# Pooling values multiplied once per block, by 144 columns, with the overlap added in f32

### What is the reference?

```python
POOL_WINDOWS = (2, 4, 8, 16)            # one per group of 128 channels
def multiscale_pool(p, w_mix, ch_scale):
    cs = cumulative sum of p over the tokens, with a leading 0
    for g, w in enumerate(POOL_WINDOWS):
        lo = cs at max(t + 1 - w, 0)
        cnt = min(t + 1, w)
        pooled[g] = (cs[t + 1] - lo) / cnt - p[t]     # channels of group g
    mixed = einsum('bsgc,gcd->bsgd', pooled, w_mix)
    return mixed * ch_scale

def token_mix(h, ...):
    q, k, v, pin = split(h @ w_in)                    # 512, 128, 128, 512 columns
    a = sliding_window_sink_attention(q, k, v, sinks) # window 128
    return concat([a, multiscale_pool(pin)]) @ w_out
```

### What was edited?

Each group's values of block n are multiplied once, by a matrix of 144 columns: 128 for the block's own rows, and 16 for what they add to the first 16 rows of block n + 1. The result takes 288 columns in each of two banks. ScalarE copies columns 16 to 127 to `pool_v` as before and the last 16 of each group to a small f32 buffer, `tail_v`; VectorE adds the buffer of the block before to the first 16 columns (`ptail`) and writes them to `pool_v`. `mix_out` waits for both. `pools(-1)` makes the tail of the block ahead of the first one, with 16 columns alone.

```diff
-    amat_d = din("amat", [128, 12 * 128], BF16)
+    amat_d = din("amat", [128, 8 * 144], BF16)
...
+        def pooled(b):
+
+            return ps[:, b:b + 2, 0:288].rearrange("p a (c q) -> p a c q", c=2)
...
-        amat = W[:, 20 * PG:20 * PG + 1536].rearrange("p (s n) -> p s n", n=128)
+
+        amat = W[:, 20 * PG:20 * PG + 1152].rearrange("p (s n) -> p s n", n=144)
+        tail_v = [W[:, 20 * PG + 1152 + i * 128:20 * PG + 1280 + i * 128].bitcast(F32) for i in range(2)]
...
+            def pools(n):
+
+                b2 = take(2)
+                spot["pool", n] = b2
+                if n < 0:
+                    e.wait_ge(*at("mix_ld", "masks"))
+                    e.wait_ge(*at("vcopy", 0))
+                for g in range(4):
+                    lo = 128 if n < 0 else 0
+                    ins = e.matmul(ps[:, b2 + g // 2, g % 2 * 144 + lo:g % 2 * 144 + 144], lhsT=vp[:, (n + 1) % 6, 128 + g * 128:256 + g * 128],
+                                   rhs=amat[:, g + (4 if n == 0 else 0), lo:144], start=True, stop=True)
+                ins.then_inc(*up("pools", n))
+                bank.give(b2, 2, ("ptail", n), ("tcopy", n)) if n >= 0 else bank.give(b2, 2, ("tcopy", n))
...
-                b2 = take(1)
-                spot["pool", n] = b2
-                if n == 0:
-                    e.wait_ge(*at("mix_ld", "masks"))
-                a0 = 8 if n == 0 else 4
-                for g in range(4):
-                    e.matmul(ps[:, b2, g * 128:(g + 1) * 128], lhsT=vp[:, sp_, 128 + g * 128:256 + g * 128], rhs=amat[:, g, :], start=True, stop=False)
-                    ins = e.matmul(ps[:, b2, g * 128:(g + 1) * 128], lhsT=vp[:, sc_, 128 + g * 128:256 + g * 128], rhs=amat[:, a0 + g, :],
-                                   start=False, stop=True)
-                ins.then_inc(*up("pools", n))
-                bank.give(b2, 1, ("pcopy", n))
+                pools(n)
                 bank.give(b, 2, ("attn", n))
 
             def mix_out(n):
                 b = take(2)
                 spot["out", n] = b
                 e.wait_ge(*at("pcopy", n))
+                e.wait_ge(*at("ptail", n))
                 e.wait_ge(*at("attn", n))
...
                 elif (b, h) == (0, 1):
                     proj_qk(0, 0)
                     proj_qk(0, 1)
+                    pools(-1)
...
+            def tails(n):
+
+                b2 = spot.get(("pool", n), 0)
+                e.wait_ge(*at("pools", n))
+                if n >= 1:
+                    e.wait_ge(*at("ptail", n - 1))
+                e.activation(out=tail_v[n % 2].rearrange("p (a c q) -> p a c q", a=2, c=2), in_=pooled(b2)[:, :, :, 128:144],
+                             func=AF.Copy).then_inc(*up("tcopy", n))
+
             def attend(n):
                 b2 = spot.get(("pool", n), 0)
                 e.wait_ge(*at("pools", n))
                 if n >= 2:
                     e.wait_ge(*at("mixed", n - 2))
-                e.activation(out=pool_v[n % 2].rearrange("p c q -> p (c q)"), in_=ps[:, b2, :], func=AF.Copy).then_inc(*up("pcopy", n))
+                e.activation(out=pool_v[n % 2].rearrange("p (a c) q -> p a c q", a=2)[:, :, :, 16:128], in_=pooled(b2)[:, :, :, 16:128],
+                             func=AF.Copy).then_inc(*up("pcopy", n))
+                tails(n)
                 e.wait_ge(*at("den", n))
...
                 elif (b, h) == (0, 1):
                     qk(0, 0)
                     qk(0, 1)
+                    tails(-1)
...
+            def ptail(n):
+                b2 = spot.get(("pool", n), 0)
+                e.wait_ge(*at("tcopy", n))
+                if n >= 2:
+                    e.wait_ge(*at("mixed", n - 2))
+                e.tensor_tensor(out=pool_v[n % 2].rearrange("p (a c) q -> p a c q", a=2)[:, :, :, 0:16], in0=pooled(b2)[:, :, :, 0:16],
+                                in1=tail_v[(n - 1) % 2].rearrange("p (a c q) -> p a c q", a=2, c=2), op=ALU.add).then_inc(*up("ptail", n))
...
                 denom(0)
+                ptail(0)
                 attn(0)
...
                     if n:
                         mix_centre(n - 1)
                     if n + 1 < NOWN:
+                        ptail(n + 1)
                         attn(n + 1)
...
                     elif i == 20:
-                        e.wait_ge(*at("pools", 31))
+                        e.wait_ge(*at("ptail", 31))
...
-        am = np.concatenate([gen[0], gen[1], gen[1] if half else first], axis=0)
-        m["amat"] = np.ascontiguousarray(am.transpose(1, 0, 2)).reshape(128, 12 * 128).astype(bf)
+        after = gen[0][:, :, 0:16]
+        am = np.concatenate([np.concatenate([gen[1], after], axis=2), np.concatenate([gen[1] if half else first, after], axis=2)], axis=0)
+        m["amat"] = np.ascontiguousarray(am.transpose(1, 0, 2)).reshape(128, 8 * 144).astype(bf)
```

### What does the profiler show before the change?

One profiled execution on the slowest core, in us unless ns is written; L12 is line 12 of the kernel. 1 busy time (PEld: TensorE's weight loads), 2 busy tenths in 40 slices (PEclk: granted clock), 3 DMA queues, 4 the chain that ended last, 5 costly groups with the idle time before them and its releaser, 6 DMA issues.

```text
span 2301.0 us, 30888 instructions; the slowest of 8 cores (2292.6 to 2301.0 us)
## 1 busy us (share of the span) xinstructions
PE 2202.0 (96%) x10900; PEld 1033.2 (45%) x10900; DVE 1316.7 (57%) x2025; ACT 582.8 (25%) x883; POOL 388.1 (17%) x448
## 2 busy tenths in 40 slices
PE   2989999999999999998999997999999999999997
PEld 1434444444444555553444443444444444444443
DVE  4316876767675876546678764545454545454514
ACT  4114111111111111145676661111111111111110
POOL 4004311111110110002443442101010101010101
PEclk9999999999999999999999998999999999999998
DMA  9994433434342434635975566222121213121300
GB/s 247 188 178 156 132 128 112 134 104 142 97 142 80 164 115 138 161 91 138 240 190 162 147 151 169 71 77 78 69 78 69 83 65 87 60 87 60 105 1 37
DMA packets 124823, 272.33 MB, mean 118 GB/s; under 512 B 10432, under 2 KB 58688, under 8 KB 124544
## 3 DMA queue, kind: packets, MB, share of 16 engines
q1 hardware_dynamic: 86640, 157.55, 23.4%
q0 software_dynamic: 29392, 97.79, 16.7%
q10 hardware_dynamic: 8640, 15.02, 1.8%
HBM read 232.04 MB, written 75.51 MB: 134 GB/s over the span
## 4 chain that ended last, share of the span: by engine, by line
PE 88%; DMA 3%; DVE 3%; issue 3%; POOL 1%; ACT 1%; SPq 1%; DVEq 0%; ACTq 0%; POOLq 0%
PE ps L311 49%; PE ps L318 26%; PE ps L405 4%; PE ps L336 3%; PE ps L345 3%; DMA t_W<-adaT 1%; DVE t_stt L745 1%; PE ps L374 1%; DMA scr_x<-t_xs 1%; PE ps L361 1%; PE ps L379 1%; SPq L1216 0%; DMA scr_n<-t_xs 0%; DMA t_xs<-x_c 0%; PE ps L388 0%
## 5 line engine op out<-in xcount | busy, mean ns | idle before, releaser
L311 PE MATMUL ps<-t_hT,t_W 128*128 128x512 bf16 (+1 forms) x5968 | 1241.4, 370 | 19.5 <-DVE t_aT L741 19.5
L311 PEld LDWEIGHTS ps<-t_hT,t_W 128*128 128x128 bf16 x5968 | 584.3, 98 | 673.6 <-issue 31.3
L318 PE MATMUL ps<-t_W,t_aT 128*128 128x512 bf16 x2860 | 623.0, 380 | 7.7 <-DVE t_aT L741 7.7
L741 DVE TENSOR_TENSOR t_aT<-ps,t_sg 128x512 bf16<-128x512 f32 (+1 forms) x374 | 248.0, 664 | 559.5 <-ACT t_sg L532 559.4
L532 ACT ACTIVATE t_sg<-ps 128x512 bf16<-128x512 f32 (+1 forms) x374 | 216.0, 578 | 1307.5 <-PE ps L311 1212.3
L318 PEld LDWEIGHTS ps<-t_W,t_aT 128*128 128x128 bf16 x2860 | 280.2, 98 | 346.2 <-issue 10.9
L1050 POOL TENSOR_TENSOR t_rs<-t_rs,t_mhalf 128x1 f32<-128x1 f32 x187 | 165.4, 884 | 1432.8 <-DVE t_rs L752 1432.1
L745 DVE BATCH_NORM_STATS2 t_stt<-t_xs 128x6 f32<-128x512 f32 x366 | 234.4, 682 | 47.3 <-DMA t_xs<-x_c 19.0
L985 DVE TENSOR_TENSOR ps<-ps,t_gate 128x512 f32<-128x512 f32 x122 | 84.8, 695 | 194.1 <-PE ps L318 194.1
L538 ACT ACTIVATE t_hT<-t_hT,t_msc 128x512 bf16<-128x512 bf16 (+1 forms) x124 | 86.5, 780 | 146.5 <-DMA t_hT<-scr_n 146.5
L405 PE MATMUL ps<-t_W,t_aT 128*128 128x512 bf16 x512 | 115.7, 379 | 0.0
(11 more groups left out here) (125 smaller groups left out, 1066.2 us busy)
## 6 DMA issues: line engine op xcount, KB each, us to landing
t_xs<-scr_x SPq DMA_DIRECT2D x92, 512.0 KB, 4.6
scr_x<-t_xs POOLq DMA_DIRECT2D x65, 512.0 KB, 3.1
t_xs<-x_c SPq DMA_DIRECT2D x57, 512.0 KB, 4.4
t_xs<-adaT SPq DMA_DIRECT2D x48, 512.0 KB, 4.3
t_W<-wgu POOLq DMA_DIRECT2D x44, 512.0 KB, 11.4
out_c<-t_xs POOLq DMA_DIRECT2D x32, 512.0 KB, 3.0
scr_n<-t_xs ACTq DMA_DIRECT2D x53, 256.0 KB, 2.0
t_hT<-scr_n SPq DMA_DIRECT2D x52, 256.0 KB, 6.0
```

Source lines behind the costliest of these rows:

```text
L311: ins = e.matmul(ps[:, b + gu, 0:T], lhsT=W[:, o:o + 128], rhs=H[0][:, 0:T // 32, kc, :], start=(kc == 0), stop=(kc == 7))
L318: ins = e.matmul(ps[:, k, :], lhsT=aT[:, fc, b * 128:(b + 1) * 128], rhs=W[:, o:o + 512], start=(fc == 0), stop=(fc == NFC - 1))
L741: e.tensor_tensor(out=aT[:, fc, 0:T], in0=ps[:, b + 1, 0:T], in1=sgt[:, fc % 2, 0:T], op=ALU.mult).then_inc(*up("act", (f, t, fc)))
```

### How fast was the old version?

| | |
|---|---|
| time, median of 3 runs | 2634.78 us (2457.42 to 2731.78) |
| profiled execution, its own time | 2302.57 us |
| its span (core 5, the slowest) | 2301.0 us |
| spans of all cores | 2292.6 to 2301.0 us |
| granted TensorE clock, mean by core | 0.986 to 0.992 |
| PE busy | 2202.0 us (96%) |
| VectorE (DVE) busy | 1316.7 us (57%) |
| ScalarE (ACT) busy | 582.8 us (25%) |
| GpSimd (POOL) busy | 388.1 us (17%) |
| chain that ended last | PE 88%, DMA 3%, DVE 3%, issue 3% |

### What was expected?

TensorE was taken to bound the mixer, busy 88.14 of 90 us. Terms -6.4 + 7.6 gave about 1 us on a 2301 us span, nothing measurable; the forecast was 2620 us, between 2450 and 2720, from unprofiled runs.

### Faster or slower?

New time over old: 1.0037, so close to no change.

The changed kernel took 2313.14 us in the median of 8 runs (2310.25 to 2564.94), the kernel before 2486.78 us in the median of its 8 (2303.38 to 2731.78). In some executions one die runs at a lower granted clock and the whole takes longer; with those left out on both sides the ratio is 1.0037, 95% interval 1.0021 to 1.0053: 8.5 us slower on 2304 us.

A forecast was written before the change was run, and what follows sets the result against it.

The forecast's parts named there:

- The level: Whole kernel: predicted 2620 us, between 2450 and 2720, the range set by unprofiled runs of before scattering from 2457 to 2732.
- the strongest way to slower: Mixer: the bank wait occurs at every block and VectorE's lateness feeds itself, 32 times 1.9 us or 61 us, giving 2680.
- The place: Output projection at n = 12, 16, 20, 24 waits for VectorE's addition in the next block's pooling pair; early tiles lose nothing.
- The waits' size: Output projection in 4 blocks: TensorE stalls some 1.9 us each behind centring and addition, 7.6 us more.
- The gain, 6.4 us: Mixer pooling: half the matmuls removed, 0.46 us a block becomes about 0.26, 0.20 us less, 32 times.
- The added work: Mixer: 64-wide copy on idle ScalarE; 64-wide VectorE addition mostly fits the attention product's 0.42 us wait for ScalarE.

### Why the prediction missed the time and got the place right

The main cause, shown by experiment: the pooling result needs two banks now, and the pair is only free once VectorE has done the tail addition, which stands behind 1.27 us of centring in its queue. In the first block of each of seven tiles the output projection is handed exactly this pair; in four of them the pair comes free too late, and TensorE idles 9.3 to 9.4 us. Putting the second q column of a tile into the bank that k had left, with all work of the change kept, took these waits away and brought the mixer, from the first to the last output projection, from 342.5 us to 329.6 to 331.4 us (333.5 us before the change). With the tail addition issued ahead of the centring the waits halved, and the mixer took 334.9 to 336.7 us. A wait for the centring in those four blocks of the kernel before, with no other change, lengthened the mixer by 7.5 us and the whole kernel by a ratio of 1.0034. The change itself measured 1.0037; that the two are so near is chance, as the change has longer waits and slower matmuls behind them but also shorter pooling.

Point by point:

- **The level, 2620 us, between 2450 and 2720: wrong, and this is the step that failed.** I took the forecast and its range from three unprofiled runs of the kernel before, which scatter from 2457 to 2732 us. The profiled execution's own 2302.57 us stood in the same table, and all its cores agreed within 8.4 us. That was the level of the kernel: 33 of 40 later executions of the kernel before took 2301.6 to 2308.2 us, and the changed kernel took 2313.14 us. The change was forecast at +1.2 us (-6.4 + 7.6) and measured at +8.5 us; none of the sizes I weighed, not even the 61 us of the strongest way to slower, reaches a range that begins 147 us above the profiled execution.
- **The place: right.** The prediction named the output projection of n = 12, 16, 20 and 24, waiting for VectorE's addition in the pair of the next block's pooling, and no wait in the early tiles. The trace after has these four and no other. The way to slower that was named, such a wait in all 32 blocks, did not occur.
- **The waits' size: too small.** I took 1.9 us each, 7.6 us: 1.53 us to the end of the centring and 0.37 us for all that follows. The waits are 2.25, 2.25, 2.60 and 2.25 us, and the steps from one output projection to the next grew by 2.4 to 2.8 us (11.97 to 14.38 us at n = 16), 10.0 us in sum. From the end of the centring to the matmul it is 0.71 us: the addition ends at 1221.36 and the matmul starts at 1221.93, 0.57 us later. These 0.57 us are TensorE's own queue. Five wait instructions stand between, the freed bank's first, some 0.1 us apart.
- **The clock: not in the sum at all.** After two of the four waits, on each of the eight cores, the 16 matmuls took 5.0 to 5.3 us instead of 3.62. On core 3 the two steps behind them took 10.53 and 10.31 us instead of 8.89, 3.1 us in the two.
- **The gain, 6.4 us: too large.** An ordinary step did shrink by 0.20 us (9.98 to 9.78), as worked out, but only 21 of the 31 steps did, 4.2 us. With half the pooling matmuls left out and nothing added, the mixer gained 4.9 us, in 22 steps. The four steps into the first block of a middle tile were 11.98 us with and without those matmuls. Before the change VectorE is busy 11.21 of 11.95 us there, so it seems to set the pace, not TensorE. The Trainium skill, "TensorE: Matmul & The Clock Gate", section "Wait — 56ns, not 53.3ns?", gives about 56 ns between matmuls of 128 columns; the trace has 0.46 us for eight, 57 ns, and agrees.
- **The added work: hidden, right.** ScalarE's second copy took 0.22 us in a stretch where it idled 3 us, VectorE's addition 0.22 us. With the bank changed, the complete change was left 3.4 us below before (330.1 us in the median of the cores, against 333.5) where the halved matmuls alone gave 4.9 us. Of the 1.5 us between, some 0.5 us are the wider matmuls (9.78 us a step instead of 9.76), and 0.4 to 2.1 us, by core, lie in the two steps behind blocks 20 and 24, where on core 1 TensorE waits 1.8 us for ScalarE's copy of a q column. That wait comes with the new bank, not with the added work.

The balance for core 3, all against the kernel before: 4.2 us less in 21 steps, 10.0 us more in the four with a wait and 3.1 us more behind two of them make 8.9 us; the mixer took 342.5 us instead of 333.7 us, 8.8 us more.

Open: the part from the last output projection to the end was 915.6 to 916.6 us before and up to 920.9 us after. TensorE's one long wait there, at the start of the second feed-forward, was 17.0 us on core 3 after and 11.4 us before. It lay between 11.2 and 17.1 us in all kernels of this study, and what sets it was not tried.

### What carries over to other kernels?

When a result moves from one buffer to two, or is freed by another engine, list for each later user of the pool which event it now waits for, and where that event stands in its engine's queue. Price the release as the end of the releasing operation plus the wait instructions that stand ahead of the matmul in TensorE's queue: the first passes soon after the release and each further one costs some 0.1 us here. A late event that is waited for first, as the bank is here, pays for all that stand behind it; waiting for it last would save some 0.4 us each time by this estimate (0.57 less 0.15 us), which no run tried. Add the slower matmuls behind an idle stretch. A level for the time is taken from the profiled execution when the few timed runs scatter more than the effect.

### What did the runs show of the hardware?

The time from the end of a releasing operation to TensorE's matmul goes by the number of wait instructions in between. Source views of the changed kernel, core 3, 1221.2 to 1222.0 us: line, sequencer of TensorE, instruction, count, duration in ns, first and last start. L298 is the wait for the bank's two readers, L408 to L410 are the waits of `mix_out`.

```profile
L298 PEldq EVENT_SEMAPHORE  x2: 51/51/51, 1221.4 to 1221.5; - x2
L408 PEldq EVENT_SEMAPHORE  x1: 51/51/51, 1221.6 to 1221.6; - x1
L409 PEldq EVENT_SEMAPHORE  x1: 51/51/51, 1221.7 to 1221.7; - x1
L410 PEldq EVENT_SEMAPHORE  x1: 51/51/51, 1221.8 to 1221.8; - x1
```

All five had been met by 1221.36, when the addition ended, and the matmul started at 1221.93. With five waits it is 0.57 us in all 32 cases (four on each core); with three, behind the centring in the kernel before with the added wait, 0.36 us in all 32; with one, ahead of the scores in the kernel before, 0.15 us. That is (0.57 - 0.15) / 4 or 0.105 us for each further wait.

The granted clock of TensorE halved behind some waits of 2.25 to 2.6 us and not behind others of the same length in the same run: behind two of the four on each core, never behind the first (n = 12). Windows of the changed kernel, core 3: stretch, length, busy us of PE, PEld, DVE, ACT, POOL, then the clock, the DMA share and GB/s; each pair is a wait and the output projection behind it.

```profile
1176.80:1179.00 2.20, 0.04 (x1) 0.00 (x0) 1.91 (x4) 1.62 (x3) 0.00 (x0) 1.00 0.95 177
1179.00:1182.60 3.60, 3.51 (x16) 1.49 (x16) 0.50 (x1) 1.66 (x3) 2.35 (x1) 1.00 0.97 131
```

```profile
1219.50:1221.90 2.40, 0.18 (x1) 0.00 (x1) 2.11 (x4) 1.68 (x3) 0.00 (x0) 0.99 0.69 200
1221.90:1225.30 3.40, 3.37 (x9) 1.20 (x10) 0.44 (x1) 1.59 (x3) 2.34 (x1) 0.50 0.01 4
1225.30:1227.10 1.80, 1.80 (x9) 0.69 (x7) 0.00 (x0) 0.00 (x0) 0.58 (x1) 1.00 0.25 100
```

The first pair stays at 2.4 GHz. In the second the clock is 0.50, the 1.2 GHz level, for 3.4 us right behind the wait: 9 matmuls where there would be 15. The Trainium skill, "TensorE: Matmul & The Clock Gate", section "What's actually happening", gives 1.2 GHz as the clock of an idle TensorE and 2.4 GHz as that of a busy one, and these rows agree with the two levels. Behind the four waits of 1.7 us that were added to the kernel before, the 16 matmuls took 3.61 us each time on the slowest core, so the clock wasn't lowered there. It makes a wait's price uneven: 2.4 us, or 4 us with the matmuls behind it.
